# Laying the entry, the compression and the decode rows of a two-layer decoder step beside their neighbouring stages

### Which function is being tuned?

```python
for l in range(DEPTH):
    # the same for the prompt rows and, with their states and caches, for the decode rows
    h = rmsnorm(x, w_norm[l])
    a_val, a_gate, z_a, b_in, z_b, q, kv, gate, z_c = split(h @ w_in[l])   # 1024 x 3096
    q = rope(rmsnorm(q, g_q[l]), pos)
    k = rope(rmsnorm(k, g_k[l]), pos)
    y_a = conv_mixer(a_val * sigmoid(a_gate), ...)  # depthwise conv of 31, layernorm, swish, 256 x 256
    y_b = pool_mixer(b_in, ...)                     # trailing means over 2, 4, 8, 16
    kcb, vcb = compress(k_cmp), compress(v_cmp)     # blocks of 32 rows: gelu(flat @ w1) @ w2
    o = gates . (attention over kcb, over 8 selected blocks, over a window of 256)
    x = x + concat(y_a * silu(z_a), y_b * silu(z_b), o * silu(z_c)) @ w_out[l]
# outputs: y of both groups, and all states and caches of both
```

### What was edited?

Three of the five barriers of a layer stay. While the weights land, the first four tiles are loaded, normalised and transposed, and the decode rows are normalised. The decode rows' projection becomes seven more groups of the first tile, the building of the diagonals follows that tile, and the copies of the old states are issued at the sixth. The compression's matmuls stand between the groups behind the last tile, with weights loaded earlier into the two x buffers. The decode rows' convolution is a product on GpSimd and a sum by matmul with a 0/1 matrix; its five steps, with the pooling, are units of phase C's ring at query tiles 1 to 5. Buffers are placed anew, so that the ones alive together don't overlap. The core of the diff:

```diff
...
         e.dma_start(out=P.PTI[0:16], in_=D['ptab_t']).then_inc(g.s, g.dma())
+    for kc in range(NWS):
+        sp_w_in_load(e, P, l, kc)
+    for t in range(2):
+        sp_a_load(e, P, l, t)
+
+
+def sp_enter_rest(e, P, l):
+    D = P.D
+    for kc in range(NWS, 8):
+        sp_w_in_load(e, P, l, kc)
+    for t in range(2, 4):
+        sp_a_load(e, P, l, t)
+    v = P.vec_load
+    w = P.vec2_load
+    e.dma_start(out=P.cvec, in_=D['cvec'][l]).then_inc(w.s, w.dma())
...
+def pe_enter(e, P, l):
+    if l == 0:
+        e.wait_ge(P.dve_s0.s, P.dve_s0.at('ptf'))
+        e.matmul(P.PS[7][:, 0:16], P.SEL8[0:16, :], P.PTF[0:16, :], start=True, stop=True).then_inc(P.pe_s0.s, P.pe_s0.up('idx'))
+    pe_s0_transposes(e, P, l)
+    for t in range(4):
+        pe_a_transposes(e, P, l, t)
+
...
+def act_enter(e, P, l):
...
+    for kc in range(2, NWS):
+        act_w_cast(e, P, l, kc)
+    e.wait_ge(a.s, a.at(('ssq', l)))
+    act_a_square(e, P, l, 0)
+    act_a_square(e, P, l, 1)
+    act_w_cast(e, P, l, 5)
+    act_a_ht(e, P, l, 0)
+    act_a_ht(e, P, l, 1)
+    act_w_cast(e, P, l, 6)
+    act_a_square(e, P, l, 2)
+    act_a_square(e, P, l, 3)
+    act_w_cast(e, P, l, 7)
+    act_a_ht(e, P, l, 2)
+    act_a_ht(e, P, l, 3)
...
+def dve_enter(e, P, l):
...
+        dve_w_cast(e, P, l, kc)
+    dve_a_h(e, P, l, 0)
+    dve_a_h(e, P, l, 1)
+    dve_w_cast(e, P, l, 5)
+    dve_w_cast(e, P, l, 6)
+    dve_a_h(e, P, l, 2)
+    dve_a_h(e, P, l, 3)
+    dve_w_cast(e, P, l, 7)
...
+def sp_s0_states(e, P, l):
+
+    D = P.D
+    o = P.out_st
+    e.dma_start(out=D['conv_s'][l, :, 0:29, :], in_=D['state_conv'][l, :, 1:30, :]).then_inc(o.s, o.dma())
+    e.dma_start(out=D['pool_s'][l, :, 0:14, :], in_=D['state_pool'][l, :, 1:15, :]).then_inc(o.s, o.dma())
...
@@ -494,9 +566,11 @@
 def a_items(t):
 
     if t == NT:
-        return [(NB - 1, 'rs', 0)] + [(NB - 1, n, c) for n in ('pw', 'pl') for c in range(2)] + [(NB - 1, 'tg', 0), (NB - 1, 'tp', 0)]
+        m = NB - 1
+        return [(m, 'rs', 0), (m, 'pl', 0), (m, 'pl', 1), (m, 'tg', 0), (m, 'tp', 0), (m, 'pw', 0), (m, 'pw', 1)]
     b = t // BT
-    return [(b + db, n, c) for db, n, c in A_SLOTS[t % BT] if b + db >= 0]
+    rows = [(0, 's0', j) for j in range(len(S0_COLS))] if t == 0 else []
+    return [(b + db, n, c) for db, n, c in A_SLOTS[t % BT] if b + db >= 0] + rows
 
...
+        if t == 1:
+            sp_s0_out(e, P, l)
+        if t == 5:
+            sp_s0_states(e, P, l)
...
+    elif name == 's0':
+        c0, cw = S0_COLS[c]
+        e.wait_ge(P.act_s0.s, P.act_s0.at(('ht', l)))
+        for kc in range(8):
+            i = e.matmul(ps[0:N, 0:cw], P.HTs[:, kc, :], P.WINB[:, kc, c0:c0 + cw], start=kc == 0, stop=kc == 7)
     elif name == 'cv':
...
-    for it in a_items(NT):
+    last = a_items(NT)
+    pe_b_positions(e, P, l)
+    pe_a_group(e, P, l, last[0])
+    pe_b_hidden(e, P, l)
+    for it in last[1:]:
         pe_a_group(e, P, l, it)
 
...
+        if t == 0:
+            act_s0(e, P, l)
         act_a_square(e, P, l, t + 5)
+        if t == 0:
+            e.wait_ge(P.dve_a.s, P.dve_a.at((l, 'half')))
+            for c in range(2):
+                for j in range(0, 31, 2):
+                    e.activation(P.DG[:, c, j, :], P.identf[:], AF.Identity, scale=P.wdw[:, c, j:j + 1]).then_inc(a.s, a.up((l, 'diag')))
     act_a_norm(e, P, l, NB - 1)
 
...
+        if t == 3:
+            pool_a_mixer_weights(e, P, l)
+        elif t == 4:
+            pool_a_pool_weights(e, P, l)
+        elif t == 7:
+            pool_b_second(e, P, l)
+        elif t == 9:
+            pool_b_second_half(e, P, l)
+        elif t == 12:
+            pool_b_first(e, P, l)
     pool_a_deviation(e, P, l, NB - 1)
...
         if t > 0:
             dve_a_keys(e, P, l, t - 1)
+        if t == 1:
+            dve_s0(e, P, l)
...
-    for it in a_items(NT):
+    last = a_items(NT)
+    dve_b_positions(e, P, l)
+    for it in last[0:5]:
         dve_a_group(e, P, l, it)
-
-
-
+    dve_b_cubes(e, P, l)
+    for it in last[5:]:
...
+def pool_b_first(e, P, l):
+    c = P.cast_c
+    e.wait_ge(P.dve_a.s, P.dve_a.at((l, 'hb', NT - 1)))
+    for kv in range(2):
+        for g in range(2):
+            e.dma_start(out=P.w1h[kv][g * 64:g * 64 + 64], in_=P.D['w1h'][l, :, kv]).then_inc(c.s, c.dma(l))
...
+def pe_b_positions(e, P, l):
+    p = P.pe_c
+    e.wait_ge(P.cast_c.s, P.cast_c.at(l))
+    e.wait_ge(P.cast_c2.s, P.cast_c2.at(l))
+    e.wait_ge(P.dve_a.s, P.dve_a.at((l, 'kn', NT - 1)))
+    for kv in range(2):
+        for r in range(32):
+            for g in range(2):
+                pr = slice(g * 64, g * 64 + 64)
+                i = e.matmul(P.PS[kv][pr, 0:1], P.w1h[kv][pr, r, :], P.pet[pr, kv, r:r + 1], start=r == 0, stop=r == 31)
+        i.then_inc(p.s, p.up((l, 'peb', kv)))
...
+def pe_b_hidden(e, P, l):
+    p = P.pe_c
+    e.wait_ge(P.act_a.s, P.act_a.at((l, 'vx', NT - 1)))
+    e.wait_ge(P.dve_a.s, P.dve_a.at((l, 'ka', NT - 1)))
+    for r in range(32):
+        for kv in range(2):
+            for g in range(2):
+                pr = slice(g * 64, g * 64 + 64)
+                og = g if kv == 0 else 1 - g
+                i = e.matmul(P.PS[2 + kv][og * 64:og * 64 + 64, 0:127], P.w1h[kv][pr, r, :],
+                             P.KT2[pr, 2 * kv, r:r + 16 * 126 + 1:16], start=r == 0, stop=r == 31)
+    i.then_inc(p.s, p.up((l, 'u')))
...
+def pe_b_second(e, P, l):
+    p = P.pe_c
+    e.wait_ge(P.pool_b.s, P.pool_b.at(('w2', l)))
+    e.wait_ge(P.dve_c.s, P.dve_c.at((l, 'h', 0)))
+    e.matmul(P.PS[0][:, 0:127], P.w2K, P.H[:, 0, :], start=True, stop=True).then_inc(p.s, p.up((l, 'kc')))
+    e.wait_ge(P.dve_c.s, P.dve_c.at((l, 'h', 1)))
+    e.matmul(P.PS[1][0:127, 0:128], P.H[:, 1, :], P.w2V, start=True, stop=True).then_inc(p.s, p.up((l, 'vc')))
...
+def pool_c_start(e, P, l):
+
+    z = P.pool_c2
+    w = P.cast_w
+    e.wait_ge(P.pe_a.s, P.pe_a.at((l, 'it', NB - 1, 'zc', 3)))
+    e.wait_ge(P.pool_a.s, P.pool_a.k)
+    e.memset(P.QALL[64:128, 0], 0.0).then_inc(z.s, z.up())
+    e.wait_ge(z.s, z.k)
+    e.memset(P.QALL[0:64, 1], 0.0).then_inc(z.s, z.up(('queries', l)))
+    e.wait_ge(z.s, z.k)
+    for i in range(2):
...
+def pool_sample_rows(e, P, l):
...
+    e.wait_ge(P.pj_load.s, P.pj_load.at(l))
...
-    e.tensor_scalar(P.w2V, P.w2V, 0.5, None, ALU.mult).then_inc(q.s, q.up(('w2', l)))
-    PJ2 = P.PJ2
+    for n in range(3):
+        pool_gather(e, P, l, 0, n)
+    e.memset(P.QPAD[0:N], 0.0).then_inc(q.s, q.up())
+    e.wait_ge(P.row_load.s, P.row_load.at(l))
+    e.wait_ge(P.pool_c2.s, P.pool_c2.k)
+    e.wait_ge(q.s, q.k)
+    e.tensor_tensor(P.CX[0:120], P.CX[0:120], P.CW[0:120].unsqueeze(1).to_broadcast([120, 4, 256]), ALU.mult).then_inc(q.s, q.up(('cx', l)))
...
+def pe_c_rows(e, P, l, b, k):
...
+    if k == 0:
+        e.wait_ge(P.pool_s.s, P.pool_s.at(('cx', l)))
+        for i4 in range(4):
+            i = e.matmul(b[0:N, 0:256], P.CSUM[0:120, i4, :], P.CX[0:120, i4, :], start=i4 == 0, stop=i4 == 3)
+    elif k == 1:
+        e.wait_ge(P.pool_s.s, P.pool_s.at(('qpad', l)))
+        for h in range(8):
+            i = e.transpose(bfv(b)[:, h * N:(h + 1) * N], P.QPAD[0:N, h, :], P.identb[0:N, 0:N])
...
     if qt + 1 < NT:
         out.append((qt + 1, 'n'))
+    if 1 <= qt <= 5:
+        out.append((qt, 'd', qt - 1))
     return out
 
...
 
 def sp_phase_c(e, P, l):
-    e.wait_ge(P.pool_c2.s, P.pool_c2.at(('zero', l)))
+    sp_a_queries(e, P, l, NT - 1)
+    e.wait_ge(P.out_q.s, P.out_q.k)
+    e.wait_ge(P.pool_c2.s, P.pool_c2.at(('queries', l)))
     for qt in range(3):
         sp_c_queries(e, P, l, qt)
+    sp_a_close(e, P, l)
     for qt in range(2):
         sp_c_rows(e, P, l, qt)
+    sp_sample_state(e, P, l)
...
                 for l in range(DEPTH):
-                    sp_w_in_rest(e, P, l)
-                    barrier(e, P, 5 * l + 1)
-                    sp_s0(e, P, l)
-                    barrier(e, P, 5 * l + 2)
+                    sp_enter_rest(e, P, l)
+                    barrier(e, P, 3 * l + 1)
                     sp_phase_a(e, P, l)
-                    barrier(e, P, 5 * l + 3)
-                    sp_phase_b(e, P, l)
                     sp_phase_c(e, P, l)
...
+                    barrier(e, P, 3 * l + 3)
 
             @block.tensor
             def _(e):
                 for l in range(DEPTH):
-                    barrier(e, P, 5 * l + 1)
-                    pe_s0(e, P, l)
-                    barrier(e, P, 5 * l + 2)
+                    pe_enter(e, P, l)
+                    barrier(e, P, 3 * l + 1)
                     pe_phase_a(e, P, l)
-                    barrier(e, P, 5 * l + 3)
-                    pe_phase_b(e, P, l)
+                    pe_b_second(e, P, l)
                     pe_phase_c(e, P, l)
-                    barrier(e, P, 5 * l + 4)
+                    barrier(e, P, 3 * l + 2)
...
```

More of the change, by code:

```diff
@@ L175, in _consts @@
     c['hsel'] = hsel
+    csum = np.zeros((120, 4, 16), np.float32)
+    for n in range(4):
+        for j in range(30):
```

(218 more changed lines are left out.)

573 lines of the change are left out of this document (230 added, 343 removed).

### What did one profiled run look like?

The page is one execution under the profiler, slowest core; times in us unless marked ns, Lnnn a source line. Parts: engine busy times, 40 slices in busy tenths (PEclk is TensorE's granted clock), DMA queues, the critical chain, the costliest instruction groups (busy, mean ns, idle before and its releaser), DMA issues.

```text
span 2229.2 us, 38711 instructions; the slowest of 8 cores (2192.7 to 2229.2 us)
## 1 busy us (share of the span) xinstructions
PE 1473.1 (66%) x12456; PEld 829.4 (37%) x12456; DVE 830.9 (37%) x2215; ACT 878.1 (39%) x1596; POOL 518.8 (23%) x627
## 2 busy tenths in 40 slices
PE   0278779723788887665614888776247888876665
PEld 0134334311344444455501443332213444445454
DVE  2234344335554432222122333342455554423312
ACT  1254333102467775332224433321025677833322
POOL 2146445441000001011102555464310000011010
PEclk9789999855899998786756999998559999986867
DMA  8711111173232212986884111112632222149685
GB/s 237 165 60 60 55 39 48 47 134 66 70 96 83 73 63 63 166 148 110 142 262 123 57 60 53 41 31 76 110 61 86 90 86 80 55 76 170 119 142 106
DMA packets 122829, 212.26 MB, mean 95 GB/s; under 512 B 47122, under 2 KB 96062, under 8 KB 111854
## 3 DMA queue, kind: packets, MB, share of 16 engines
q0 software_dynamic: 24576, 81.68, 21.8%
q1 hardware_dynamic: 98062, 128.12, 19.4%
HBM read 249.97 MB, written 49.22 MB: 134 GB/s over the span
## 4 chain that ended last, share of the span: by engine, by line
PE 47%; DMA 15%; DVE 15%; issue 9%; ACT 6%; POOL 6%; SPq 1%; DVEq 1%; ACTq 0%; POOLq 0%
PE ps L598 8%; PE ps L1428 6%; PE ps L605 5%; DMA arena<-cache_slc,IDX 4%; PE ps L1467 4%; PE ps L656 4%; PE ps L1439 4%; DMA KT<-cache_cmp,IDX 3%; DMA arena<-g_k 2%; PE ps L1723 2%; PE ps L1704 2%; DMA arena<-w_dw 2%; ACT arena L1792 2%; PE ps L1917 1%; PE ps L1892 1%
## 5 line engine op out<-in xcount | busy, mean ns | idle before, releaser
L1505 ACT ACTIVATE arena<-ps 128x512 bf16<-128x512 f32 (+4 forms) x788 | 421.0, 601 | 166.4 <-PE ps L1467 121.8
L1439 PE MATMUL ps<-arena,KA 128*128 128x512 bf16 x544 | 203.1, 380 | 42.0 <-DVE arena L1597 38.5
L1467 PEld LDWEIGHTS ps<-VX,arena 128*128 128x128 bf16 x2896 | 156.5, 97 | 176.1 <-issue 132.4
L1467 PE MATMUL ps<-VX,arena 128*128 128x65 bf16 x2896 | 206.7, 194 | 14.5 <-ACT arena L1505 7.4
L598 PE MATMUL ps<-arena 128*128 128x512 bf16 x896 | 204.4, 385 | 3.7 <-DVE arena L977 3.6
L1629 POOL MEMSET arena<- 128x1568 bf16 x2 | 2.8, 1403 | 701.6 <-SPq L227 701.6
L656 PE MATMUL ps<-arena 128*128 128x512 bf16 (+2 forms) x768 | 149.7, 352 | 0.0
L1428 PE MATMUL ps<-arena 128*128 128x512 bf16 x512 | 132.8, 407 | 19.3 <-DVE arena L1597 9.9
L598 PEld LDWEIGHTS ps<-arena 128*128 128x128 bf16 x896 | 87.6, 99 | 107.7 <-issue 10.6
L605 PE MATMUL ps<-arena 128*128 128x512 bf16 x496 | 122.4, 409 | 0.0
L1704 PE MATMUL ps<-identb,arena 128*128 128x128 bf16 x768 | 77.4, 280 | 49.4 <-ACT arena L1792 31.1
(11 more groups left out here) (354 smaller groups left out, 2624.9 us busy)
## 6 DMA issues: line engine op xcount, KB each, us to landing
arena<-w_in SPq DMA_DIRECT2D x16, 1548.0 KB, 14.2
stage<-xp SPq DMA_DIRECT2D x16, 512.0 KB, 3.3
arena<-qT_d SPq DMA_DIRECT2D x128, 64.0 KB, 3.2
arena<-xp SPq DMA_DIRECT2D x16, 512.0 KB, 4.5
x<-arena SPq DMA_DIRECT2D x16, 512.0 KB, 2.9
stage<-x SPq DMA_DIRECT2D x16, 512.0 KB, 3.3
arena<-x SPq DMA_DIRECT2D x16, 512.0 KB, 4.5
y_p<-arena SPq DMA_DIRECT2D x16, 512.0 KB, 2.7
```

The costliest lines, as they stand in the source:

```text
L1439: i = e.matmul(b[:], P.KA[:, g, keys], P.QA[qt % 3][g].rearrange("p a b -> p (a b)"), start=True, stop=mask is None)
L1467: i = e.matmul(bank[:, h4 * 65:(h4 + 1) * 65], pt[:, h4 * 128:(h4 + 1) * 128], P.VX[:, kt, 1 if kind == 'w' else 0, g, :], start=first and ...
L1505: e.activation(P.PT[C_PT[u]][0:rows, :], P.PS[C_BANK[u]][0:rows, :], AF.Exp, scale=0.125).then_inc(a.s, a.up((l, 'exp') + u))
```

### How fast was the old version?

| | |
|---|---|
| time, median of 3 runs | 2234.68 us (2230.05 to 2236.38) |
| profiled execution: its time, its span | 2230.74 us, 2229.2 us |
| busy: TensorE matmul, VectorE, ScalarE, GpSimd | 66%, 37%, 39%, 23% of the span |
| 0 to 70 us: TensorE busy, DMA share | 0.60 us, 0.79 |
| 70 to 115 us: TensorE busy, DMA share | 16.34 us, 0.77 |
| 115 to 130 us: TensorE busy, ScalarE busy | 6.50 us, 13.28 us |
| 130 to 520 us: TensorE busy, granted clock | 269.83 us, 0.85 |
| load of one `w_in` slice, of one x tile | 1548.0 KB, 512.0 KB |
| moved in the first fortieth of the span | 237 GB/s |

### Did it help?

The edit saved 6.7% of the run time.

The changed kernel takes 2088.4 us (median of 4 runs, 2081.91 to 2157.8) where the kernel before took 2233.72 beside it: a ratio of 0.9326, 95% interval 0.931 to 0.9341. That is 145.3 us less; 184 were forecast. Two of the four runs, 2093.59 and 2157.8, fell into the chip's slower state, in which the cores of a die show a lower granted clock, so the ratio and the times compared from here on leave such runs out: 2082.6 us for the changed kernel (2081.91 and 2083.21), 151.2 less, and for every other kernel the median of its remaining runs.

What follows compares the result with a forecast made beforehand. Stages in line behind barriers before the first tile and work between mixer and attention were to shrink: 40 us at the entry plus 52 net (64 less 12) a layer, 184 in all, 2234.7 to 2050 us, range 2005 to 2095.

Steps and rivals of the forecast that it cites:

- 184 were forecast: Whole kernel, both layers: 2 x (40 + 52) us saved, from 2234.7 to 2050 us.
- The prediction's term for the rows: Between mixer and attention: some 45 us of decode convolution rounds in line, to move to TensorE beside attention.
- 64 us forecast as removed: Between last tile's transposes and first attention matmul: of 96 us about 32 stay, so 64 go, per layer.
- The seam in line, 32 us forecast: Between mixer and attention, still in line: tail 12 us, compression matmuls 12, GELU chain 8.
- The give-back of 12 us in attention: Attention, second query tile: TensorE, in order, waits for GpSimd's product of states and weights; 12 us a layer lost.
- The entry: 40 us a layer forecast: From last weight landing to first prompt tile: 70 - 8 - 13 - 9, about 40 us a layer saved.
- 13 + 9 = 22 forecast: First tiles: 12.8 us of decode matmuls and about 9 us of diagonals and row work come back.
- 8 us for more loads, and then tile 0 starts: Layer entry: 2 MB of x at 230 GB/s adds some 8 us to the loads.
- The other way out, 2245 us,: Attention stalls at five row steps, 4 MB of state copies delay tile loads: over 90 us a layer; slower, chance 0.02.

### Why the direction was right and the gain 33 us short

**Main cause.** The change's largest gain is that the decode rows' step (convolution, pooling, products of 16 rows) no longer stands between the prompt's mixer and its attention. In the kernel before, the chain of waits from the landing of the mixer's last store at 447.9 to the first attention matmul at 528.9 was 81.0 us in layer 0, with the compression hidden beside it. The stretch from the last mixer group to attention (the seam) fell from 95.2 to 22.2 us in layer 0 and from 94.3 to 22.5 in layer 1; attention grew by 12.9 and 15.4. That is 116.5 us net over two layers, of the 150.4 by which the stretches fell. With the rows alone put back in line, in their new form, the seam was 65.9 and 63.7 us, attention was short again (346.5 and 346.1 us), and the kernel took 2133.4 us where two runs of the changed kernel took 2081.9 and 2083.2.

**New form and new place share it.** With the rows in line in their new form, one product on GpSimd and the sums on TensorE, the chain behind the store was 40.1 us; the place beside attention took these off the path. How the other 40.9 us divide is not shown. The prediction's term for the rows, 45 us for four rounds of load, product and sum, was right: in the chain of waits before they run from 475.0 to 520.0.

```profile
448.54 0.68 POOL arena L1095
...
469.54 0.72 POOL arena L1130 x4
470.35 3.52 DVE arena L1248 x4
...
475.00 2.15 DVE arena L1229
...
516.54 3.46 DVE arena L1231
```

Ahead of them GpSimd, in program order, issued the loads of the compression, of the rows and of `w_out` and zeroed buffers for 22.4 us, then pooling sums took 4.7; norm and products behind them took 8.9. The prediction named none of these 36 us. In the changed kernel GpSimd zeroes its buffers and issues `w_out` from 428.1 to 438.5, beside the compression; no run puts the rounds back without this work, or this work without the rounds. The sum was hardly hurt: 64 us forecast as removed, 73.0 and 71.8 measured.

**The seam in line, 32 us forecast, 22 measured.** The prediction added the mixer's tail, 12 us, the compression matmuls, 12, and the GELU chain, 8. Its step that failed is this adding up: the two compression passes, 2.44 and 7.57 us, run on TensorE between the tail's matmuls, the first while VectorE works on the tail. With compression moved behind the tail the stretch was 34.6 and 33.2 us, with an 11.39 us wait for its weights in it, and the kernel took 2098.2 us.

**The give-back of 12 us in attention: size right, cause not, so luck.** It was put down to one wait of TensorE at the second query tile for GpSimd's product of states and weights. There was no such wait. By the timelines of GpSimd and TensorE in layer 0 (slowest core) the product is done at 482.1, and TensorE comes to its sum at 491.1 without idling before it; on every core and in both layers the product was done at least 9 us earlier.

```profile
479.75 2.34 POOL L1355 TENSOR_TENSOR arena<-arena 120x1024 f32<-120x1024 f32 x1
...
491.09 1.90 PE L1391 MATMUL ps<-arena 120*16 120x256 f32 x8
```

Attention still grew by 12.9 and 15.4 us. By the steps between the output stores of the first six tiles (layer 0, slowest core) this is spread: 42.7, 25.0, 19.7, 19.0, 19.8, 19.5 us after, 40.3, 19.5, 18.7, 17.5, 18.2, 18.3 before, some 13 more in all, 5.5 at the second tile. VectorE's reductions for the rows (3.42 us in the chain at 492.1) stand in front of the tile's own work; the rest, down to single waits, was not separated.

**The entry: 40 us a layer forecast, 26.8 and 29.5 measured.** This is the step that cost most of the shortfall, 23.7 us over two layers. What comes back inside the first tiles was sized well: 13 + 9 = 22 forecast, 23.1 and 23.9 measured. With the decode projection as its own stage the entry was 29.8 and 29.1 us longer and the first tiles 15.1 and 16.3 shorter, and the kernel took 2099.8 us. What failed is "8 us for more loads, and then tile 0 starts". The first mixer group came at 81.4 us in layer 0, not at 70, and 53.4 us earlier than before in layer 1, not 62. Three terms were missing:

- The two buffers that the x tiles are loaded through. Tiles 2 and 3 can be loaded only when tiles 0 and 1 are scaled. In layer 1 SyncE waits for VectorE's scaling, 13.1 us at the longest (the view of its waits from 1040 to 1115: us in total, times, longest), and issues the second pair at 1082.0; so x lands after the weights. No run gives the tiles more buffers.

```profile
SPq L596 <- DVE arena L1025: 21.4, 3, 13.1
```

- The work behind the last landing. In layer 1 the second pair lands at 1095.3, and the first mixer group starts at 1111.9: squares, root, scaling and transposes in turn, then tile 0's q, k and v, with the load (3.2 us) and the preparing of a fifth tile beside them. That is 16.6 us.
- GpSimd's wait for constants. In layer 0 GpSimd, which takes its work in order, waits for them until 48 us; the decode rows' norm stands behind this wait, behind it ScalarE's casts, and so the last loads. With that wait moved behind GpSimd's part in the entry, the first group of layer 0 came 5.2 us earlier, and layer 1 did not change. The kernel's time, 2076.8 us, is not told from that of the changed kernel by the interval.

With the x tiles back behind the weights the entry was 12.9 and 7.5 us longer, the kernel 2095.5 us: preparing them early is worth less than the 16 us or so that it takes in line, because part of it still comes after the last landing.

**What the sum did not hold.** The rest of the mixer grew by 11.8 and 5.0 us, the decode stage by 2.0 and 3.7. In the mixer two causes add up. The first is compression's loads, with the GpSimd work around them: with these taken out of the mixer it took 271.7 us in layer 0, and in layer 1 271.4 to 272.4 on six cores, as in the kernel before (272.7 and 272.2); two cores took 288.1 and 289.3 at a lower granted clock, 0.85 and 0.86 from 1163 to 1440 us where the six had 0.92 to 0.94. With the rows, the barrier, the decode projection or the x tiles put back, these loads still in it, the mixer took 276.2 to 277.0 in layer 0 and 277.0 to 277.9 in layer 1. The second is the same kind of clock loss in layer 0 of the changed kernel, told below: 290.8 to 294.1 us on four cores, 275.6 to 278.4 on the others. Why the decode stage grew stays open.

**The account.** Forecast 2 x (40 + 52) = 184. The entry missed 23.7 of it; seam and attention brought 12.5 more than 104; mixer and decode took back 22.5: 184 - 23.7 + 12.5 - 22.5 = 150.3 by stretches, 151.2 by the medians.

**The other way out, 2245 us,** needed over 90 us a layer of stalls in attention and in the tile loads. Attention grew by 13 to 15. The copies of the old states are 464 and 224 KB a layer on each core, not the 4 MB that the prediction names, and cost nothing that shows: they were still in the mixer when it took 271.7 us.

**The barriers** themselves hold little: with the one between mixer and attention put back, that stretch was 7.0 and 5.6 us longer, which is the wait for a 15 KB store, and the kernel took 2090.6 us.

### To carry to other kernels

When a small job runs beside a larger one between two stages, read from the chain which of the two sets the end: here the rows and GpSimd's preparing ahead of them did, with compression hidden beside them, and compression showed a price of its own (12 and 11 us) only once they were gone. When loads are made to end a stretch, add what must still happen to the last piece that lands (16.6 us here), and ask which buffer its load waits for. Before counting on early work, look in each engine's queue for the waits that stand ahead of it.

### What did the runs show of the hardware?

A small store, awaited on SyncE, took longer when the DMA engines were busier. The 15 KB store at the mixer's end held the chain for 2.90 us before (DMA engines busy 0.53 of that time, 171 GB/s), for 6.62 and 6.75 us with the rows or the barrier put back (0.78, 187 and 185 GB/s), and for 11.46 us with compression behind the mixer's tail (0.89, 180 GB/s). These are four single stores. SyncE issued nothing while it waited, and with the rows in line their loads started only then. The Trainium skill's page "DMA: Bandwidth & Descriptors" (section "Anatomy of one DMA — SWDGE (gpsimd) path", on DMAs that GpSimd issues, where this store is SyncE's) says that a wait for a semaphore sits on the sequencer that issues, and that completion can be long when the target is HBM. The trace agrees with the first; how much of these times is the confirmation, no run here shows.

The granted clock can differ between cores of one chip in the same stretch. In the changed kernel's profiled execution, from 304 to 428 us (columns: stretch, its length, busy us with counts of TensorE, its weight loads, VectorE, ScalarE and GpSimd, granted clock, DMA share, GB/s; core 0, then core 5):

```profile
304.00:428.00 124.00, 106.50 (x775) 53.95 (x774) 48.60 (x114) 31.48 (x60) 70.42 (x68) 0.92 0.24 58
...
304.00:428.00 124.00, 113.78 (x510) 51.12 (x510) 41.39 (x104) 29.59 (x58) 61.30 (x56) 0.77 0.17 43
```

Cores 2 to 5, two of each die, had 0.77 to 0.78, the others 0.91 to 0.94, on the same program; the last group of the mixer comes 275.6 to 294.1 us after its first conv group, by core. From 310 to 370 us core 0 was granted 1.00, the upper of the clock's two levels (2.4 GHz), and from 310 to 380 us core 5 was granted 0.81, which is neither level; TensorE was busy in nearly all of either stretch (55.12 of 60 us, 68.12 of 70). In the kernel before, all eight had 0.92 or 0.93 from 304 to 428 us. With GpSimd's wait for its constants moved, cores 0 to 5 had 0.85 or 0.86 over the mixer of layer 0 (129 to 420 us) and the two others 0.92 and 0.94. In the runs with the decode rows, the barrier, the decode projection or the x tiles put back it was 0.90 to 0.97 on all eight from 304 to 410 us. What chooses the cores stays open.
